# Sparse attention on one core: values of all heads made first, outputs of two heads side by side

**Trace summary.** One profiled execution on the slowest core, in us unless ns is written; L12 is line 12 of the kernel. 1 busy time (PEld: TensorE's weight loads), 2 busy tenths in 40 slices (PEclk: granted clock), 3 DMA queues, 4 the chain that ended last, 5 costly groups with the idle time before them and its releaser, 6 DMA issues. The chain is left out here.

```text
span 2601.9 us, 41079 instructions
## 1 busy us (share of the span) xinstructions
PE 2485.8 (96%) x17441; PEld 2026.5 (78%) x17441; DVE 1376.1 (53%) x2007; ACT 855.4 (33%) x1410; POOL 982.1 (38%) x521
## 2 busy tenths in 40 slices
PE   7998999999999999999999989999997998898998
PEld 5887778888888888888877658778785777786786
DVE  6112543253253221222676499999994665566842
ACT  3213553321121110123453365544525542223231
POOL 3212414444243342344563216546523102221774
PEclk9999999999999999999999999999999999999999
DMA  3112303122222211112324303234233002102423
GB/s 135 42 50 89 122 27 111 49 74 84 84 84 83 72 50 45 49 49 66 97 74 164 95 20 135 77 108 140 77 106 126 19 15 92 37 4 88 166 75 112
DMA packets 82086, 207.68 MB, mean 80 GB/s; under 512 B 8393, under 2 KB 21745, under 8 KB 81905
## 3 DMA queue, kind: packets, MB, share of 16 engines
q1 hardware_dynamic: 74992, 192.48, 22.3%
q10 hardware_dynamic: 6912, 12.59, 1.3%
HBM read 170.81 MB, written 35.27 MB: 79 GB/s over the span
## 5 line engine op out<-in xcount | busy, mean ns | idle before, releaser
L332 PE MATMUL ps<-region_rounded,weights_hi_by_slot 128*128 128x512 f32 x2432 | 962.9, 396 | 25.1 <-DVE region_rounded L610 14.0
L334 PE MATMUL ps<-region_rounded,weights_lo_in_place 128*128 128x512 f32 x2432 | 949.2, 390 | 0.0
L333 PE MATMUL ps<-region_rounded,weights_hi_by_slot 128*128 128x512 f32 x2432 | 949.1, 390 | 0.0
L326 POOL TENSOR_TENSOR weights_lo_in_place<-wbuf,weights_hi_by_slot 128x1024 fp32r<-128x1024 f32 x194 | 484.1, 2498 | 691.9 <-ACT weights_hi_by_slot L322 691.5
L332 PEld LDWEIGHTS ps<-region_rounded,weights_hi_by_slot 128*128 128x128 f32 x2432 | 458.4, 189 | 129.5 <-issue 32.7
L334 PEld LDWEIGHTS ps<-region_rounded,weights_lo_in_place 128*128 128x128 f32 x2432 | 458.1, 188 | 96.4
L333 PEld LDWEIGHTS ps<-region_rounded,weights_hi_by_slot 128*128 128x128 f32 x2432 | 458.5, 189 | 95.4 <-issue 3.6
L322 ACT CAST weights_hi_by_slot<-wbuf 128x1024 fp32r<-128x1024 f32 x194 | 201.9, 1043 | 382.5 <-DMA wbuf<-w_mlp 216.0
L2136 DVE MAX8 gcols<-region 128x8 f32<-128x384 f32 (+5 forms) x192 | 171.6, 894 | 6.6
L2138 DVE MATCH_REPLACE8 region<-gcols,region 128x384 f32<-128x384 f32 (+5 forms) x192 | 168.2, 876 | 0.0
L1421 POOL TENSOR_TENSOR region_rounded<-region,region_rounded 128x512 fp32r<-128x512 f32 x64 | 83.0, 1297 | 215.2 <-DVE region_rounded L1576 215.2
(11 more groups left out here) (348 smaller groups left out, 3366.4 us busy)
## 6 DMA issues: line engine op xcount, KB each, us to landing
wbuf<-w_mlp SPq DMA_DIRECT2D x64, 512.0 KB, 3.6
wbuf<-w_hn SPq DMA_DIRECT2D x37, 512.0 KB, 4.1
wbuf<-w_in SPq DMA_DIRECT2D x25, 512.0 KB, 3.7
region<-xT SPq DMA_DIRECT2D x24, 512.0 KB, 6.7
xtra<-w_ada SPq DMA_DIRECT2D x32, 384.0 KB, 4.2
scratch_hn_out<-tmp ACTq DMA_DIRECT2D x48, 256.0 KB, 3.8
region<-scratch_hn_out SPq DMA_DIRECT2D x24, 512.0 KB, 7.8
wbuf<-w_att SPq DMA_DIRECT2D x20, 512.0 KB, 3.7
```

Of the source, the lines that this page charges most:

```text
L326: self.nc.gpsimd.tensor_tensor(self.m.lo4[:, n % SLOTS, :], self.m.raw4[:, n % SLOTS, :], self.m.hi4[:, n % SLOTS, :].bitcast(F32), ALU.su ...
L332: nc.tensor.matmul(out, m.hi4[:, s, w], m.rounded(hi + k, half(hf)), start=(k == 0), stop=False)
L333: nc.tensor.matmul(out, m.hi4[:, s, w], m.rounded(lo + k, half(hf)), start=False, stop=False)
L334: return nc.tensor.matmul(out, m.lo4[:, s, w], m.rounded(hi + k, half(hf)), start=False, stop=(k == KT - 1))
```

**Old kernel.**

| What | Value |
|---|---|
| median of three runs | 2606.39 us |
| the profiled execution's own time | 2603.65 us |
| its span in the trace | 2601.9 us |
| TensorE matmul busy, whole span | 2485.8 us (96%) |
| VectorE, ScalarE, GpSimd busy | 53%, 33%, 38% |
| attention stage, first and last instruction | 1957.24 to 2162.81 us |
| 1957 to 2164 us: TensorE / VectorE / ScalarE busy | 189.55 / 121.89 / 104.42 us |

**Task.**

```python
lat = rms_norm(ckv, kv_norm_g)                                   # 1024 x 128
q_abs = jnp.einsum('bshd,chd->bshc', q, w_uk) * 64 ** -0.5
...
logits = einsum('bqhc,bqkc->bqhk', qa_b, lat_sel) + bias         # 8 heads
p = jax.nn.softmax(logits, axis=-1)
o_lat = jnp.einsum('bqhk,bqkc->bqhc', p, lat_sel)                # 128 per head
...
o = jnp.einsum('bshc,chd->bshd', o_lat, w_uv)                    # 64 per head
```

**Modification.** The values of all heads (128 keys x 512 per key block) are made from the latents before unit 0 is turned, by eight matmuls of 512 columns, and copied to SBUF by ScalarE and VectorE in turn. The outputs are then made per pair of heads, with the values as the stationary operand (64 columns wide): head 2k goes to PSUM rows 0 to 63 and head 2k+1 to rows 64 to 127, features on the rows. The inverses of the two sums are spread over the same rows by two matmuls with the identity, copied to SBUF by ScalarE, and VectorE multiplies the outputs by them into place. The copy of the latent outputs, the product with `w_uv`, the division, turn and copy per block, and the transposes for `LK` in the stage before are gone. The buffers of turned probabilities go from three to four.

```diff
-                if u == 6:
-                    pe.wait_ge(lat_ready, hf + 1)
-                    turn(4, LT, hf, lat_turned)
...
-                if u == 7:
-                    dve.wait_ge(lat_turned, hf + 1)
-                    nc.vector.tensor_copy(m.chunk(LK, half(hf)), m.ps[:, 4, :]).then_inc(lk_copied, 1)
...
+            def values(kb):
+                if kb >= 4:
+                    pe.wait_ge(v_taken[kb % 2], kb // 2 - 1)
+                nc.tensor.matmul(m.ps[:, 4 + kb % 4, :], m.chunk(LT, slice(kb * P, (kb + 1) * P)), m.chunk(WUK, slice(512, 1024)),
+                                 start=True, stop=True).then_inc(v_made, 1)
...
-            def values(u):
...
-                for kb in range(b + 1):
-                    last = nc.tensor.matmul(m.ps[:, 6, 0:P], m.chunk(LK, slice(kb * P, (kb + 1) * P)),
-                                            pt[u % 3][:, kb * P:(kb + 1) * P], start=(kb == 0), stop=(kb == b))
...
+            def outputs(k):
...
+                pe.wait_ge(pt0, 2 * k + 2)
...
+                for kb in range(b + 1):
+                    for q in range(2):
+                        nc.tensor.matmul(m.ps[64 * q:64 * q + 64, pair_bank(k), 0:P], value_tile(kb)[:, (h + q) * 64:(h + q + 1) * 64],
+                                         pt[(2 * k + q) % 4][:, kb * P:(kb + 1) * P], start=(kb == 0), stop=(kb == b))
+                pe.wait_ge(inverse, k + 1)
+                for q in range(2):
+                    last = nc.tensor.matmul(m.ps[64 * q:64 * q + 64, pair_bank(k), P:2 * P],
+                                            recip[k % 2][:, q:q + 1].to_broadcast([P, 64]), m.const("ident"), start=True, stop=True)
+                last.then_inc(o_ready, 1)
...
             scores(0)
-            for u in range(N + 3):
-                if u + 1 < N:
+            scores(1)
+            for kb in range(NB):
+                values(kb)
+            for u in range(N + 1):
+                if 2 <= u + 1 < N:
                     scores(u + 1)
                 if u < N:
                     turn(u)
-                if u >= 3 and units[u - 3][1] == AH - 1:
-                    turn_outputs(units[u - 3][0])
-                if 1 <= u <= N:
-                    values(u - 1)
-                if 2 <= u < N + 2:
-                    output(u - 2)
+                if u >= 2 and u % 2 == 0:
+                    outputs(u // 2 - 1)
...
-            def take_output(u):
-                act.wait_ge(pv_ready, u + 1)
...
+            def copy_spread(k):
+                act.wait_ge(o_ready, k + 1)
...
-                if u >= 3 and units[u - 3][1] == AH - 1:
-                    take_block(units[u - 3][0])
-                if u >= 1:
-                    take_output(u - 1)
-                if u + 1 < len(units):
+                nc.scalar.copy(pt[u % 4][:, 0:w], m.ps[:, 4, 0:w]).then_inc(pt0, 1)
+                if u >= 3 and u % 2:
+                    copy_spread(u // 2 - 1)
+                if u + 1 < N:
                     exp(u + 1)
...
-                if u >= 2 and units[u - 2][1] == AH - 1:
-                    scale(units[u - 2][0])
-            scale(NB - 1)
+                if u % 2:
+                    invert_sums(u // 2)
+                    if u >= 3:
+                        scale(u // 2 - 1)
+            scale(PAIRS - 1)
```

More of the change, by code:

```diff
@@ L956, in block_one_tail @@
     kd_loaded, ckv_squared, ckv_summed, ckv_var = S("kd_loaded"), S("ckv_squared"), S("ckv_summed"), S("ckv_var")
-    ckv_rooted, ckv_inverse, lat_ready, lat_turned = S("ckv_rooted"), S("ckv_inverse"), S("lat_ready"), S("lat_turned")
-    lk_copied, wi_turned, wi_copied = S("lk_copied"), S("wi_turned"), S("wi_copied")
+    ckv_rooted, ckv_inverse, lat_ready = S("ckv_rooted"), S("ckv_inverse"), S("lat_ready")
+    wi_turned, wi_copied = S("wi_turned"), S("wi_copied")
     qabs_products, qabs_emptied = S("qabs_products"), [S(f"qabs_emptied{q}") for q in range(2)]
@@ L2158, in sparse_attention @@
     scores_ready, logits_done, max_ready, exp_ready = S("att_scores"), S("att_logits"), S("att_max"), S("att_exp")
-    turned, pt0, pt1, pv_ready, olat_ready = S("att_turned"), S("att_pt0"), S("att_pt1"), S("att_pv"), S("att_olat")
-    o_done, recip_step, o_scaled, o_turned, y_done = S("att_o"), S("att_recip"), S("att_oscaled"), S("att_oturned"), S("att_y")
+    turned, pt0, pt1 = S("att_turned"), S("att_pt0"), S("att_pt1")
+    v_made, v_taken = S("att_values_made"), [S(f"att_values_taken{q}") for q in range(2)]
+    inverse, o_ready, spread_copied, y_done = S("att_inverse"), S("att_o_and_spread"), S("att_spread_copied"), S("att_y")
     sel0 = m.wflat[:, 1152:1408]
@@ L2164, in sparse_attention @@
     s = [m.chunk(c) for c in (16, 17, 18)]
-    pt = [m.chunk(c) for c in (19, 33, 36)]
-    olat = [m.wflat[:, q * 128:(q + 1) * 128] for q in range(2)]
-    otok = m.wflat[:, 512:1024]
+    pt = [m.chunk(c) for c in (19, 33, 35, 36)]
+    spread = [m.wflat[:, q * P:(q + 1) * P] for q in range(2)]
     nmax, sums = [m.wflat[:, 1024 + 16 * q:1024 + 16 * q + 8] for q in range(2)], [m.wflat[:, 1064 + 16 * q:1064 + 16 * q + 8] for q in range(2)]
-    recip = m.wflat[:, 1120:1128]
+    recip = [m.wflat[:, 1120 + 2 * q:1122 + 2 * q] for q in range(2)]
     bank_set = [m.psflat[:, q * 1024:(q + 1) * 1024] for q in range(2)]
@@ L2172, in sparse_attention @@
     units = [(b, h) for b in range(NB) for h in range(AH)]
+    N = len(units)
+    PAIRS = N // 2
     wide = [0]
@@ L2175, in sparse_attention, with value_tile, pair_bank @@
         wide.append(wide[-1] + (b >= 4))
+    def value_tile(kb):
+        return m.wflat[:, 4096 + 512 * kb:4608 + 512 * kb]
+    def pair_bank(k):
+        return 6 + k % 2
     with nc.Block() as block:
@@ L2209, in turn @@
                     pe.wait_ge(pt0, u)
+                else:
+                    pe.wait_ge(v_taken[0], NB // 2)
+                    pe.wait_ge(v_taken[1], NB // 2)
                 if b >= 4 and wide[u]:
@@ L2215, in turn @@
                 last.then_inc(turned, 1)
-            def values(u):
-                b, h = units[u]
-                pe.wait_ge(pt0, u + 1)
+            def outputs(k):
+                b, h = units[2 * k]
+                pe.wait_ge(pt0, 2 * k + 2)
                 if b >= 4:
[L2221 to L2225, removed]
-                for kb in range(b + 1):
-                    last = nc.tensor.matmul(m.ps[:, 6, 0:P], m.chunk(LK, slice(kb * P, (kb + 1) * P)),
-                                            pt[u % 3][:, kb * P:(kb + 1) * P], start=(kb == 0), stop=(kb == b))
-                last.then_inc(pv_ready, 1)
@@ L2231, in output @@
[L2231 to L2245, removed]
@@ L2247, in _ @@
-            N = len(units)
-            scores(0)
-            for u in range(N + 3):
-                if u + 1 < N:
+                    pe.wait_ge(pt1, wide[2 * k + 2])
+                if k >= 2:
+                    pe.wait_ge(y_done, k - 1)
+                for kb in range(b + 1):
+                    for q in range(2):
+                        nc.tensor.matmul(m.ps[64 * q:64 * q + 64, pair_bank(k), 0:P], value_tile(kb)[:, (h + q) * 64:(h + q + 1) * 64],
+                                         pt[(2 * k + q) % 4][:, kb * P:(kb + 1) * P], start=(kb == 0), stop=(kb == b))
@@ L2268, in exp, with take_values @@
                                      accum_out=sums[b % 2][:, h:h + 1]).then_inc(exp_ready, 1)
-            def take_output(u):
-                act.wait_ge(pv_ready, u + 1)
[L2272 to L2279, removed]
+            def take_values(kb):
+                act.wait_ge(v_made, kb + 1)
+                nc.scalar.copy(value_tile(kb), m.ps[:, 4 + kb % 4, :]).then_inc(v_taken[0], 1)
+            def copy_spread(k):
+                act.wait_ge(o_ready, k + 1)
+                if k >= 2:
+                    act.wait_ge(y_done, k - 1)
+                nc.scalar.copy(spread[k % 2], m.ps[:, pair_bank(k), P:2 * P]).then_inc(spread_copied, 1)
+            take_values(0)
             exp(0)
+            for kb in range(2, NB, 2):
+                take_values(kb)
             for u, (b, h) in enumerate(units):
                 act.wait_ge(turned, u + 1)
-                if u >= 3:
-                    act.wait_ge(pv_ready, u - 2)
+                if u >= 4:
+                    act.wait_ge(o_ready, u // 2 - 1)
                 w = min(P * (b + 1), HALF)
-                nc.scalar.copy(pt[u % 3][:, 0:w], m.ps[:, 4, 0:w]).then_inc(pt0, 1)
-                if u >= 3 and units[u - 3][1] == AH - 1:
-                    take_block(units[u - 3][0])
-                if u >= 1:
-                    take_output(u - 1)
-                if u + 1 < len(units):
+                nc.scalar.copy(pt[u % 4][:, 0:w], m.ps[:, 4, 0:w]).then_inc(pt0, 1)
+                if u >= 3 and u % 2:
+                    copy_spread(u // 2 - 1)
+                if u + 1 < N:
                     exp(u + 1)
-            take_output(len(units) - 1)
-            take_block(NB - 1)
+            copy_spread(PAIRS - 1)
```

(34 more changed lines are left out.)

**Forecast.** Bound in late blocks by nearly always busy TensorE and a chain through the engines. Savings of 10.4, 3, 0.9 and 1 us against costs of 6 and 2 us were given as -8 us: 2598 us, range 2586 to 2610.

**Effect.** About level: a run takes 0.46% less time than it did.

The changed kernel takes 2596.27 us (median of five runs, 2594.38 to 2597.74) beside 2608.79 us for the kernel before (five runs); the ratio is 0.9954 with a 95% interval of 0.9939 to 0.9969. In a later session, with five runs of the changed kernel and 15 of the one before, it was 2594.45 us beside 2603.51 us, ratio 0.9967 (0.9955 to 0.9980). So it is 5 to 16 us faster by the intervals, 12.5 and 9.1 us by the medians; the forecast was 2598 us.

The account below looks back on a forecast made before the run.

Parts of the forecast that it names:

- The boundaries, 1.5 us seven times, 10.4 us: At block boundaries in the attention, dropping division, turn and copy saves 1.5 us each, seven times, 10.4 us.
- The two heads run side by side, as products of 128\*64 do in the stage behind: Value products of two heads overlap, halving that work; a pair's 32 output instructions in block 7 take 1.97 us.
- The forecast's way to the other side: The two heads' products don't overlap; even units' chains gain about 35 us in all, time 2633 us; slower had chance 0.17.
- TensorE's freed time turns into waiting: In the late blocks, a pair's outputs stand behind each even unit's turn, so its chain keeps 1.97 us against 1.95 us.
- The first turn 6 us later: At the attention's start, making the values of all heads delays the first turn by about 6 us.
- The small blocks, rid of a copy, 1 us less: The attention's small blocks, no longer copying the latent outputs, give back 1 us.
- The late blocks 2 us more: Blocks 4 to 7, sixteen pairs, cost 2 us more, with the spread of divisors adding about 0.2 us to even units' chain.
- The end 3 us sooner: The end of the attention, at 2162.81 us in the kernel before, comes about 3 us sooner.
- The transposes of the latents, 0.9 us: In the stage before the attention, leaving out the eight transposes saves 0.9 us.

**Why the prediction was right, and which step of it failed.**

The change gains because the end of each block of queries is gone. That the products with the values run on half the array each is not where the gain comes from; it keeps the new order of work from costing more than the old one. With the division, turn and copy at the block ends left out, the old kernel's attention took 193.4 us instead of 205.8; the changed kernel's takes 202.5, so it gives three quarters of those 12.4 us back inside the attention. The stage ahead got 2.9 us shorter.

- *The boundaries, 1.5 us seven times, 10.4 us.* Right. Leaving the block ends out of the old kernel took 10.3 us off ahead of the last turn, and the scores across the last boundary came 4.60 us apart instead of 6.09.
- *The two heads run side by side, as products of 128\*64 do in the stage behind.* Right. The 576 output instructions take 38.8 us of TensorE, where the 576 value instructions took 76.3 us. With the loops exchanged so that one head follows the other they take 58.1 us, and the kernel takes 2616.7 us, slower than before. The forecast's way to the other side had the right mechanism with too large a size, 35 us against 20.5 us; even in that order the trace has starts of the two heads 0.05 us apart, instead of 0.11, where one follows the other. The Trainium skill (TensorEngine Tiling (Array Packing), Overview) gives up to 2x for a 64-wide stationary operand. The trace agrees, as an upper bound: the changed loop order alone is worth 3.17 over 1.80 us, 1.8 times, in a pair of block 7.
- *TensorE's freed time turns into waiting, because a pair's outputs stand between the turn of an even unit and the scores of the next one.* Right. TensorE's wait for the exponential went from 8.7 to 38.8 us, and a pair in block 7 takes 9.16 us where two units took 9.21. With the outputs moved behind the scores in TensorE's order, nothing else changed, the attention fell from 202.5 to 179.2 us and the kernel to 2573.7 us.
- *The first turn 6 us later.* Right: 6.16 us, for the values of all heads. (At the scores' rate, 1.94 us for four instructions, sixteen are 7.8 us and not 7.5; they took 8.48 us, partly at a granted clock of 0.76.)
- *The small blocks, rid of a copy, 1 us less.* This step failed. Against the old kernel without block ends, blocks 1 to 3 take 2.4 us more. A pair in block 2 takes 4.58 us where two units took 4.35. The forecast had the outputs and the spread lengthen the chain of even units in the late blocks alone, but they stand ahead of the next scores in the small blocks too, and take more there than the missing copy gives. With the spread and its copy left out the pair in block 2 takes 4.36 us, as before the change, and with the outputs moved behind the scores 4.04 us. In blocks 1 to 3 ScalarE no longer waits the 6.3 us for the products that it copied, but waits 5.2 us for the maximum, where it waited 1.0, and 21.0 us for the turned tiles, where it waited 15.3.
- *The late blocks 2 us more.* The mechanism was right, the size too small: blocks 4 to 6 take 3.1 us more than in the old kernel without block ends. A pair got 0.3 us longer in block 4, and only in block 7 does it take about what two units took.
- *The end 3 us sooner.* Mis-sized: 3.44 us behind the last turn, and another 1.06 us in block 7 beyond its boundary, most of it between the last two turns (3.44 us instead of 4.32).
- *The transposes of the latents, 0.9 us.* Mis-sized for the kernel: the stage ahead got 2.9 us shorter. Put back, the transposes cost 1.2 us there; the other 1.6 us go with a stretch in which the old code's traces show a granted clock of 0.94, those of the new code 1.00. By its median the kernel with the transposes put back was 4.7 us slower, which the 1.2 us do not explain; in its one trace 2.9 us lie in the attention, where the code is the same and the granted clock was lower.

The forecast's terms add up to -7.3 us, not to the -8 it gives. The misses are of both signs, and that the sum came out near is in part luck: -6.2 us in the first pair of traces (2.9 ahead of the attention, 3.3 in it, where the forecast had 0.9 and 6.4), -7.5 us with the changed kernel's second trace (2.9 and 4.6), 12.5 and 9.1 us less by the medians of two sessions. What the medians have beyond the traces is not settled. The profiled execution of the kernel before, 2603.65 us, lies at the low end of its runs and that of the changed kernel, 2597.74 us, at the high end of its five. The stages ahead of the change alone shift by more than 5 us from trace to trace: the first load of the weights `w_mlp` comes at 491.9 to 497.4 us in eight traces, in no order that follows the code.

**What to carry to other kernels.**

Halving TensorE's work on the values gained nothing here, as the engine then waited in the same chain. Look for what stands, in its order, between the step that closes one turn of the loop and the step that opens the next, and move the work that nobody waits for out of that gap. Work at block ends that stops the pipeline is found by comparing the distance of the same instruction across a boundary with that inside a block, and that difference times the number of boundaries was the most reliable term here. When two products share the array by halves, let their instructions alternate in the program: loop order decides that, and here it was worth 20.5 us.

**What the runs showed of the hardware.**

Products in the two halves of the array's columns can start out of program order, by the records' start times. In the kernel with the loops exchanged, so that one head's output products follow the other's, all of a pair's output products (L2235) stand ahead of the spread of its divisors (L2239) in the program; the timeline of the end of a pair in block 7 has:

```profile
2157.68 0.19 PEld L2239 LDWEIGHTS ps<-con,wbuf 128*64 128x64 f32 x2
2157.68 0.32 PE L2239 MATMUL ps<-con,wbuf 128*64 128x128 f32 x1
2157.79 0.27 PE L2235 MATMUL ps<-region,wbuf 128*64 128x128 f32 x1
...
2157.84 0.27 PE L2239 MATMUL ps<-con,wbuf 128*64 128x128 f32 x1
2157.90 0.38 PE L2235 MATMUL ps<-region,wbuf 128*64 128x128 f32 x2
```

A spread product (L2239) starts 0.11 us ahead of the outputs (L2235) that precede it, and the same shows again at the end of that kernel's attention. The Trainium skill (TensorE: Matmul & The Clock Gate, Part 3: Packing small matmuls — row/col tiling) says that matmuls start and end in program order. These records differ: by them a product in one half started before products in the other half that stand ahead of it in the program.

The granted clock at the attention's start differs between the kernels and also between traces of one kernel. In the kernel before it was 0.51 from 1957.5 to 1968.0 us. In the changed kernel's first trace it was 0.70 from 1972 to 1976 us, in its second 1.00 from 1973.3 to 1993.3 us, and the attention of this same code differs by 1.3 us between the two. With the spread left out it was 0.50 from 1967.6 to 1981.3 us. Why it fell in one trace and not in the other, the runs don't say.
